# The first expert pair gathered, transposed and contracted in column halves, with dummy products in two waits and one more far block on TensorE

## What was changed

It has six parts.

- In routing, the first column half of pair 0 is transposed inside the contraction of the second half, and copied out by ScalarE alone; the gate and up products of blocks 0 to 3 use it, with the second half's transposes between blocks 1 and 2. The second half is copied to SBUF by ScalarE instead of VectorE.
- Because blocks 0 to 3 are now channels 0 to 511, the gate and up weights of pair 0 are loaded with each partition's channels in two runs of 4 KB instead of one of 8 KB, and a second copy of the gain in this order is loaded (`gain_first`).
- The products with which VectorE makes `pair_mix` come after pair 0's hidden values instead of before; `s_pm` is signalled twice.
- Six dummy products on zeros stand ahead of the first transposes, and five on the identity ahead of the first projection.
- Twelve dummy products (bf16, 512 columns) stand between the halves of pair 15's gate and up products.
- The other far block of the last token block in layer 1 goes through TensorE too (`far_diag` has two matrices), and VectorE's `far_rows(1, 3, ks=(0,))` is gone.

Renumbered waits on signals and the merged small-vector tile are cut from the diff.

```diff
@@ -86,11 +86,11 @@
         psum_row = mix[:, 320:384]
         coef = mix[:, 384:448]
         gains = sb("gains", 4 * KD)
+        gain_first = sb("gain_first", LAYERS * KD)
         r_bias = sb("r_bias", LAYERS * 36)
         w_r = sb("w_r", KD * 36)
-        b_s = sb("b_s", 4)
-        q_gain = sb("q_gain", 1)
-        k_gain = sb("k_gain", 2)
+        vectors = sb("b_s_and_head_gains", 8)
+        b_s, q_gain, k_gain = vectors[:, 0:4], vectors[:, 4:5], vectors[:, 5:7]
         kc_gain = mix[:, 256:320]
         pe = mix[:, 320:352]
         ssq = sb("ssq", 4 * NB)
...
@@ -179,13 +179,16 @@
         spill = spill_t[:, :].rearrange("p (g t) -> p g t", g=4)
         pool_b = R[:, 7168:8192]
         pool_sc = R[:, 6144:7168]
-        far_diag = TMP[:, 0:P]
+        far_diag = TMP[:, 0:2 * P].rearrange("p (k t) -> p k t", k=2)
         gain_v = gains[:, :].rearrange("p (n k) -> p n k", n=4)
+        gain_f = gain_first[:, :].rearrange("p (l k) -> p l k", l=LAYERS)
         zeros = TMP[:, 0:1024]
         wg_rows = t["w_exp_gate"].rearrange("l g e (p k) f -> (l g e) p (k f)", k=KD)
         wu_rows = t["w_exp_up"].rearrange("l g e (p k) f -> (l g e) p (k f)", k=KD)
+        wg_first, wu_first = [t[name].rearrange("l g e (h p k) f -> (l g e) p h (k f)", h=2, k=4)
+                              for name in ("w_exp_gate", "w_exp_up")]
         wd_rows = t["w_exp_down"].rearrange("l g e (p j) d -> (l g e) p (j d)", j=2)
...
@@ -478,6 +481,12 @@
                 s = SLOTS[l][i % 3]
                 e = l * NE + 2 * i
                 c = slice(1024 * h, 1024 * h + 1024)
+                if i == 0:
+
+                    for m, rows in enumerate((wg_first, wu_first)):
+                        sp.dma_start(gu[s][:, h, m, :].rearrange("p (h n) -> p h n", h=2),
+                                     rows[e + h:e + h + 1].rearrange("a p h f -> p (a h) f")).then_inc(s_gul[h][s], 16)
+                    return
                 if i not in HALVED:
                     for m, rows in enumerate((wg_rows, wu_rows)):
                         if m not in ms:
...
@@ -533,6 +542,9 @@
             for n in (1, 2, 3):
                 load_gain(n).then_inc(s_small, 16)
+            for l in range(LAYERS):
+                sp.dma_start(gain_f[:, l, :].rearrange("p (h k) -> p h k", h=2),
+                             t["ffn_norm"][l].rearrange("(h p k) -> p h k", h=2, k=4)).then_inc(s_small, 16)
             rb = r_bias[:, :].rearrange("p (l c) -> p l c", l=LAYERS)
             sp.dma_start(rb[:, :, 0:4], t["b_router_group"].unsqueeze(0).to_broadcast([P, LAYERS, 4])).then_inc(s_small, 16)
             sp.dma_start(rb[:, :, 4:36], t["b_router_expert"].rearrange("l g e -> l (g e)").unsqueeze(0)
...
@@ -845,8 +857,10 @@
                         scale_pool_weights(i - 13)
                 if l == 1:
                     pool.wait_ge(s_xp, pair(l, 14))
-                    g.tensor_tensor(far_diag, ident[:, :], far_weight[:, 7:8].to_broadcast([P, P]), ALU.mult)\
-                     .then_inc(s_fp, 1)
+                    for k in range(2):
+                        ins = g.tensor_tensor(far_diag[:, k], ident[:, :], far_weight[:, 4 * k + 3:4 * k + 4]
+                                              .to_broadcast([P, P]), ALU.mult)
+                    ins.then_inc(s_fp, 1)
                 for k in range(2):
                     pool.wait_ge(s_yo[k], 16 * store_fill(l, 14 - k))
                 pool.sem_inc(s_all, 1)
...
@@ -1124,13 +1138,19 @@
                 act.wait_ge(s_fh, 3 * l + 1)
                 a.activation(xg[0][:, 0:512], bank(0), ACT.Copy).then_inc(s_fr, 1)
+                act.wait_ge(s_fh, 3 * l + 2)
+                act.wait_ge(s_r5, 2 * l + 2)
+                for k in range(4):
+                    ins = a.activation(xgT[:, k, :], bank(0)[:, k * P:(k + 1) * P], ACT.Copy,
+                                       scale=gain_f[:, l, k:k + 1])
+                ins.then_inc(s_xe, 1)
                 act.wait_ge(s_fh, 3 * l + 3)
-                slots_out().then_inc(s_xe, 1)
+                a.activation(xg[0][:, 512:1024], bank(1), ACT.Copy).then_inc(s_fr, 1)
                 for i in range(MAIN):
                     act.wait_ge(s_gud, half(l, i, 1))
                     if i == 0:
-                        act.wait_ge(s_pm, l + 1)
+                        act.wait_ge(s_pm, 2 * l + 1)
                     if i:
                         act.wait_ge(s_h, pair(l, i - 1))
                     silu().then_inc(s_sil, 1)
...
@@ -1586,8 +1606,9 @@
                 link(ve.scalar_tensor_tensor(rt["B"], bank(7)[:, 0:NE], float(TILE), over0[:, :], ALU.mult, ALU.add))
                 link(tt(v3(rt["ge"]), v3(rt["ge"]), bc(rt["B"], 1, [P, NB, NE]), ALU.mult))
                 link(tt(rt["A"], rt["A"], rt["ge"], ALU.add))
-                link(tt(rt["pS"].rearrange("p (c n) -> p c n", c=2), rt["O"].rearrange("p (c n) -> p c n", c=2),
-                        bc(rt["A"], 1, [P, 2, 128]), ALU.mult))
+                tt(rt["pS"].rearrange("p (c n) -> p c n", c=2), rt["O"].rearrange("p (c n) -> p c n", c=2),
+                   bc(rt["A"], 1, [P, 2, 128]), ALU.mult).then_inc(s_r5, 1)
+                dve.wait_ge(s_r5, 2 * l + 2)
                 link(ve.tensor_reduce(rt["sl"], rt["pS"].rearrange("p (a e) -> p a e", e=NE), AX, ALU.add))
                 link(ve.tensor_copy(rt["sli"], rt["sl"]))
                 ve.tensor_single_scalar(rt["pc"], rt["sli"], 7, ALU.logical_shift_right)
...
@@ -1603,8 +1624,6 @@
                 tt(OC, bc(OCh, 2, [P, 8, 2, PAIRS]), bc(tok, 3, [P, 8, 2, PAIRS]), ALU.mult)
                 tt(OA, bc(col128[:, :], 1, [P, 8, P]), bc(rt["pm"], 2, [P, 8, P]), ALU.is_equal).then_inc(s_r7, 1)
-                dve.wait_ge(s_fh, 3 * l + 2)
-                ve.tensor_copy(xg[0][:, 512:1024], bank(1)).then_inc(s_fr, 1)
                 dve.wait_ge(s_r8, l + 1)
                 link(ve.tensor_scalar(rt["tge"], bank(4)[:, 0:PAIRS], float(SEQ) - EMPTY, -float(SEQ), ALU.is_ge, ALU.mult))
...
@@ -1613,7 +1632,8 @@
                 ve.tensor_scalar(scatter_at[:, :], bank(4)[:, 0:PAIRS], EMPTY, None, ALU.add)
                 dve.wait_ge(s_xp, pair(l, 0))
-                slots_out(n).then_inc(s_xe, 1)
+                tt(xgT[:, 4:8, :], bank(1).rearrange("p (k t) -> p k t", k=4),
+                   bc(gain_f[:, l, 4:8], 2, [P, 4, P]), ALU.mult).then_inc(s_xe, 1)
                 dve.wait_ge(s_r2, l + 1)
                 e2 = rt["expo"][:, 16:20]
                 ve.tensor_reduce(rt["sE"], rt["expo"][:, 0:16].rearrange("p (b n) -> p b n", b=NB), AX, ALU.add)
...
@@ -1635,8 +1655,11 @@
                 ve.tensor_copy(over_tab[0:1, MAX_OVER:MAX_OVER + 1], rt["nsr"][0:1, :])
                 link(ve.tensor_scalar(rt["is_last"], rt["pc"], float(MAIN - 1), None, ALU.is_equal))
                 link(tt(last_weight, weight, rt["is_last"], ALU.mult))
-                tt(far_weight, weight, last_weight, ALU.subtract)
-
+                tt(far_weight, weight, last_weight, ALU.subtract).then_inc(s_pm, 1)
+
+            def mix_pair():
+
+                OA = rt["OA"].rearrange("p (a n) -> p a n", a=8)
                 pm = pair_mix.rearrange("p (b n) -> p b n", b=NB)
                 for b in range(NB):
                     ins = ve.tensor_scalar(pm[:, b, :], OA[:, b, :], last_weight[:, b:b + 1], None, ALU.mult)
...
@@ -1668,6 +1691,8 @@
                     if i + 1 < MAIN and i != OV:
                         dve.wait_ge(s_xp, pair(l, i + 1))
                         slots_out(n).then_inc(s_xe, 1)
+                    if i == 0:
+                        mix_pair()
                     if 1 <= i <= MAIN - 2 and i != OV + 1:
                         rows_out(i - 1)
                     if i == OV:
...
@@ -1737,7 +1762,6 @@
                     ve.scalar_tensor_tensor(x3[:, 2, :], YL[:, 1, 2, :], far_weight[:, 6:7], x3[:, 2, :],
                                             ALU.mult, ALU.add).then_inc(s_x3, 1)
                 if b == 2:
-                    far_rows(1, 3, ks=(0,))
                     dve.wait_ge(s_fp, 2)
                 for h in range(2):
                     last_rows(1, b, h)
...
@@ -1815,7 +1837,13 @@
             def kv_rows(kind):
                 return lambda b: kv_at(kind, b)
+            pe_.wait_ge(s_const, 1)
+            for _ in range(6):
+                mm(bank(7)[:, 0:P], zeros[:, 0:P], zeros[:, P:2 * P], start=True, stop=True)
+            pe_.wait_ge(s_const, 2)
             x_transpose(0)
+            for _ in range(5):
+                mm(bank(7)[:, 0:P], ident[:, :], ident[:, :], start=True, stop=True)
             project(0, 0)
             x_transpose(1)
             x_transpose(2)
...
@@ -2047,6 +2075,13 @@
             logits(0, 2)
             logits(0, 3)
+            def first_slots(h):
+
+                xv = xg[0][:, 512 * h:512 * h + 512].rearrange("p (c k) -> p k c", k=4)
+                for k in range(4):
+                    ins = te.transpose(bank(h)[:, k * P:(k + 1) * P], xv[:, k, :], ident[:, :])
```

(51 more changed lines are left out.)

## The computation

```python
for layer in range(2):
    if layer % 2 == 0:
        proj = jnp.einsum('bsd,de->bse', rms_norm(x, mix_norm_even[0]), w_in[0])
        ...                                   # gMLP gating (ya), sparse attention (yb)
        x = x + jnp.einsum('bse,ed->bsd', jnp.concatenate([ya, yb], axis=-1), w_out[0])
    else:
        x = x + multiscale_pool(rms_norm(x, mix_norm_odd[0]), w_pool[0], b_pool[0], pool_scale[0])
    x = x + hierarchical_moe(rms_norm(x, ffn_norm[layer]), ...)

def hierarchical_moe(xn, ...):
    ...                                       # combine: top-1 group, top-2 experts in it, softmax weights
    for g in range(4):                        # 4 groups of 8 experts, 1024 -> 256 -> 1024
        h = silu(einsum('bsd,edf->bsef', xn, w_gate[g])) * einsum('bsd,edf->bsef', xn, w_up[g])
        y = y + einsum('bsef,efd->bsd', h * combine[:, :, g, :, None], w_down[g])
    return y
```

## Baseline

| | before |
|---|---|
| median of 3 runs | 838.71 us (837.7 to 839.01) |
| profiled execution, its own time | 838.77 us |
| span of its profile | 837.0 us |
| TensorE matmul busy | 771.8 us (92%) |
| VectorE, ScalarE, GpSimd busy | 254.2, 247.8, 100.7 us |
| DMA | 256.61 MB, mean 307 GB/s |
| chain that ended last | PE 79%, DMA 8%, DVE 4%, ACT 3%, DMA issue on SyncE 3% |

### Its profile

The page is one execution under the profiler, slowest core; times in us unless marked ns, Lnnn a source line. Parts: engine busy times, 40 slices in busy tenths (PEclk is TensorE's granted clock), DMA queues, the critical chain, the costliest instruction groups (busy, mean ns, idle before and its releaser), DMA issues.

```text
span 837.0 us, 10189 instructions
## 1 busy us (share of the span) xinstructions
PE 771.8 (92%) x3886; PEld 365.6 (44%) x3889; DVE 254.2 (30%) x588; ACT 247.8 (30%) x592; POOL 100.7 (12%) x167
## 2 busy tenths in 40 slices
PE   7999999989999999999997998899899999797976
PEld 5544544555555563433333333289333333232322
DVE  1011517675554164111111011263811111111106
ACT  4321346464443531211111121265122112111112
POOL 3000000000000001213322003140010111101011
PEclk9999999999999999999998999999999999899999
DMA  7897225123000686999999999998999999999996
GB/s 270 239 278 310 102 50 226 60 98 95 1 1 1 236 324 238 416 417 421 415 421 420 418 413 416 406 421 352 396 378 419 418 420 420 422 418 421 414 400 274
DMA packets 78025, 256.61 MB, mean 307 GB/s; under 512 B 28033, under 2 KB 29569, under 8 KB 58264
## 3 DMA queue, kind: packets, MB, share of 16 engines
q1 hardware_dynamic: 69336, 240.12, 73.7%
q0 software_dynamic: 8640, 15.83, 5.0%
HBM read 245.35 MB, written 26.21 MB: 324 GB/s over the span
## 4 chain that ended last, share of the span: by engine, by line
PE 79%; DMA 8%; DVE 4%; ACT 3%; SPq 3%; issue 3%; DVEq 0%; POOLq 0%; ACTq 0%
PE ps L2101 24%; PE ps L1802 12%; PE ps L2118 11%; PE ps L1961 7%; PE ps L2095 3%; DMA w_pair<-in_w_exp_up_dram 3%; PE ps L1871 3%; DMA rest<-in_w_exp_down_dram 3%; PE ps L2019 3%; PE ps L1883 2%; PE ps L2028 2%; PE ps L2067 2%; PE ps L1782 2%; PE ps L2260 2%; SPq L489 1%
## 5 line engine op out<-in xcount | busy, mean ns | idle before, releaser
L2101 PE MATMUL ps<-w_pair,tmp 128*64 128x512 f32 x704 | 166.3, 626 | 23.8 <-issue 9.7
L2101 PEld LDWEIGHTS ps<-w_pair,tmp 128*64 128x64 f32 x704 | 52.8, 144 | 123.2 <-issue 107.7
L1802 PE MATMUL ps<-w_pair,norm 128*128 128x512 f32 (+1 forms) x256 | 100.2, 551 | 1.8 <-ACT norm L937 1.8
L1239 DVE TENSOR_TENSOR tmp<-tmp,ps 128x256 f32<-128x256 f32 x32 | 13.5, 421 | 257.2 <-ACT tmp L1112 257.2
L1112 ACT ACTIVATE tmp<-ps 128x256 f32<-128x256 f32 x32 | 12.3, 383 | 241.8 <-PE ps L2101 241.8
L2101 PE MATMUL ps<-norm,tmp 128*64 128x512 f32 x320 | 71.3, 596 | 2.8 <-ACT tmp L1107 1.8
L2118 PE MATMUL ps<-w_pair,tmp 128*64 128x512 f32 x296 | 69.9, 598 | 3.6 <-ACT tmp L1115 2.0
L1802 PEld LDWEIGHTS ps<-w_pair,norm 128*128 128x128 f32 x256 | 49.1, 194 | 49.7 <-issue 46.4
L796 POOL DMA_INDIRECT expert_rows<-tmp x30 | 30.1, 1003 | 283.5 <-DVE tmp L1661 259.0
L790 POOL DMA_INDIRECT tmp<-norm_rows,tmp x30 | 30.8, 1026 | 234.7 <-DVE tmp L1611 187.0
L1661 DVE COPY tmp<-ps 128x512 f32<-128x512 f32 x30 | 20.7, 692 | 93.0 <-PE ps L2118 93.0
(11 more groups left out here) (265 smaller groups left out, 887.2 us busy)
## 6 DMA issues: line engine op xcount, KB each, us to landing
w_pair<-in_w_exp_gate_dram SPq DMA_DIRECT2D x40, 1024.0 KB, 19.3
w_pair<-in_w_exp_up_dram SPq DMA_DIRECT2D x40, 1024.0 KB, 21.5
w_pair<-in_w_exp_down_dram SPq DMA_DIRECT2D x32, 1024.0 KB, 21.2
rest<-in_w_exp_down_dram SPq DMA_DIRECT2D x24, 1024.0 KB, 6.3
norm<-in_w_exp_up_dram SPq DMA_DIRECT2D x20, 1024.0 KB
norm<-in_w_exp_gate_dram SPq DMA_DIRECT2D x20, 1024.0 KB
w_pair<-in_w_in_dram SPq DMA_DIRECT2D x4, 2048.0 KB, 13.7
norm<-expert_rows SPq DMA_DIRECT2D x16, 512.0 KB, 8.4
```

The costliest lines, as they stand in the source:

```text
L1239: return ve.tensor_tensor(out, in0, in1, op)
L1802: ins = mm(bank(4 + i % 4)[:, 0:n], xT[:, k, b * P:(b + 1) * P], w[:, k, :], start=(k == 0), stop=(k == KD - 1))
L2101: ins = mm(bank(2)[64 * a:64 * a + 64, :], xgT[:, k, 64 * a:64 * a + 64], gu[w][:, a, :, k * FE:(k + 1) * FE], start=(k == 0), stop=(k == ...
```

## Forecast, written ahead of the run

It took TensorE's routing chain, which releases the DMA weight stream, and VectorE's gapless end as bounds; 1.1 + 0.9 + 1.4 + 1.0 + 1.5 = 5.9 us, 5.5 kept: 838.7 - 5.5 = 833.2 us, range 830.7 to 836.6.

## On the chip

Change in run time: -0.8%.

The changed kernel took 831.28 us (median of 4 runs, 830.24 to 831.92) against 838.21 us (836.83 to 839.01) for the kernel before on the same chip: 6.9 us less, a ratio of 0.992 with a 95% interval of 0.9908 to 0.9933. The prediction, 833.2 us, held within its range of 830.7 to 836.6.

What follows compares the result with a forecast made beforehand.

Steps and rivals of the forecast that it cites:

- the last wait: Pair 15, between its halves: dummies fill the idle gap, so the second half runs faster; 1.4 us counted in layer 0.
- the first pair: Routing, first expert pair: transposing one column half inside the contraction removes idle time; 1.1 us in layer 0, 0.9 in layer 1.
- the start: Kernel start: the first eight transposes and first projection get faster; 1.5 us taken of 2.3, since a load may hold it.
- the 0.4 that it dropped: Whole kernel: the terms summed to 5.9 us, but the forecast subtracted 5.5, keeping nearly all as later stages run in series.
- Routing sets the start of the weight stream: Routing: the first pair's products free the slots that the DMA refills, so an earlier first pair moves the whole stream forward.
- Layer 1 counts as well: Layer 1 routing: the earlier first pair takes 0.9 us off, less than layer 0's 1.1, as the DMA had other loads queued.
- The far block moved to TensorE: End of layer 1: the 2.47 us block opening VectorE's chain moves to TensorE; together with the faster second half, 1.0 us.
- the two added products of 0.86 us: End of layer 1, TensorE: they mostly use up the faster half; outlasting VectorE was part of the slower case, 840.5 us.

## Afterwards

### Why the prediction was right, and where its terms were off

The main cause of the gain is the first expert pair in column halves. Without it, and with the other three parts, the kernel took 834.02 us against 831.28 for the changed one; with it alone 835.34 against 838.04 for the kernel before. That is 2.7 us both ways, of 6.9 in all. It covers the split transposes, the split loads and the later making of `pair_mix` together; no run takes these apart. Taking out the other parts one at a time cost 2.15 us (dummies at the start, 833.43 us), 1.5 us (far block on TensorE, 832.78 us) and 0.7 us (dummies in pair 15, 832.01 us). The four sum to 7.1 us; by their ratios to the kernel before they are 2.8, 2.5, 0.3 and 0.8 us, about 6.5. So they add up nearly without overlap, but each difference is uncertain by one to two microseconds, and only for the halves do the intervals with and without the part not meet.

The total came out within 2 us of the forecast partly by luck: the forecast had the last wait too large and the first pair and the start too small, and these errors offset each other. It also kept 5.5 of the 5.9 us of its sum without a row for the 0.4 that it dropped, while the parts measured one by one come to 6.5 to 7.1.

- **Routing sets the start of the weight stream: right.** The forecast was that a first pair finished earlier moves the whole stream of weights forward, by 1.1 us in layer 0 and 0.9 in layer 1. The traces show 1.0 us in each between the contraction's first product and the end of pair 0's gate and up products (17.4 to 16.4 us in layer 0, at equal clock), made of the idle time between transposes, copies and products, as predicted. How much of it the stream carries to the layer's end can be read where the first half of pair 15 begins, as it waits for its weights in all eight profiles. This table has the us from the contraction's first product to there:

| kernel | layer 0 | layer 1 |
|---|---|---|
| kernel before | 214.4 | 213.7 |
| before, with the dummies of pair 15 | 214.3 | 212.1 |
| changed, without the halves | 214.0 | 214.3, low clock |
| changed | 213.4 | 212.7, low clock |
| changed, without the dummies at the start | 213.5 | 211.2 |
| changed, far block on VectorE | 213.1 | 210.9 |
| changed, without the dummies of pair 15 | 214.6, low clock | 211.8 |
| before, with the halves | 213.5 | 212.0 |

"Low clock" marks a contraction that ran about 1.6 us slower in that profile. At equal clock the halves give 0.9 us in layer 0, where the two groups (214.0 to 214.4 and 213.1 to 213.5) don't meet. Pair 3's first load was issued 1.8 us earlier against the contraction (12.3 to 10.4 us), since the first quarter's products now go ahead of four transposes, but of that only these 0.9 us reach pair 15. In layer 1 it is 1.4 us by the means, from values that lie 1.6 us apart in kernels with the same code there. Together this is 2.3 us, between the 2.0 forecast and the 2.7 by which the times differ; the rest is within the spread of the runs.
- **Layer 1 counts as well: right, its size uncertain.** The doubt was that the DMA has loads queued there. With the halves taken out, the scatter of pair 14's rows in layer 1 came 2.5 us later, 1.33 of it already there when that layer's contraction began, so layer 1 gave 1.1 us of its own in these two profiles; the table's means give 1.4.
- **The last wait: oversized, and its reason fails.** The forecast took it that the second half of pair 15 runs at low clock after the wait, 5.35 us against 3.65, and that dummies bring back 1.4 us in layer 0. In the profile of the kernel before it did so in both layers. But in two kernels without those dummies it ran at 3.65 us in both layers, after waits of 1.80 and 1.85 us in layer 0 and 2.71 and 2.74 in layer 1, where the kernel before had 2.43 and 2.72. So the wait alone doesn't decide the clock, and one profile was taken for the rule. What decides it here stays open: each kernel has one profile, so it isn't shown that the kernel before falls to the low clock there each time. The Trainium skill (TensorE: Matmul & The Clock Gate, "Part 1: The HAM clock gate") states that the monitor behind this clock runs freely and doesn't start anew with a kernel; by that, the same wait may end at either level, and the trace agrees: 2.72 us of idle led to 5.35 and 2.74 us to 3.65. And the dummies have a cost. The forecast took 1.4 of the 1.7 us for layer 0 and gave the idle gap as 2.7 us, which is layer 1's; layer 0's was 2.43, and twelve dummies take up to 2.77. In layer 0 of all five kernels with these dummies the second half began 6.28 or 6.29 us after the first and waited for no weights; without them it began 6.09 us after it in the kernel before and 5.51 and 5.46 in the other two. So they hold it back by 0.2 to 0.8 us and save 1.7 only where the clock would have been low. They were worth 0.7 us when taken out and 1.2 when added alone (interval 0.1 to 2.3).
- **The far block moved to TensorE: right in size, 1.0 predicted for the end of layer 1, 1.1 in the traces.** VectorE has an unbroken chain there, opened by rows read back from DRAM; the block of 2.47 us, which was said to open it, stands inside it. In four profiles with the block on VectorE, 8.73 or 8.74 us passed from the first of these additions to the last four; in four with it on TensorE 7.65 or 7.66. The times show less clearly what this is worth (1.5 us by the medians, 0.3 by the ratios). The forecast missed what stops it from being 2.47: VectorE then waits 1.33 us for GpSimd's addition to the rows of token block 2. It also feared the two added products of 0.86 us; TensorE's last product ended at 825.46 us, and VectorE's last of four additions started at about 825.6, so they were just in time.
- **The start: undersized, and one part of it mostly didn't happen.** 1.5 us were predicted of 2.3 possible, as a load might hold the start up. The first projection went from 5.45 us to 4.04, but the eight first transposes took 1.92 us against 1.95: six products on zeros ahead of them did not bring them to the 1.04 of later ones (in one of the four profiles with these dummies they took 1.45). The second projection began 1.2 us earlier than in the kernel before. Without these dummies the changed kernel took 2.15 us longer. The kernel before is a mild case of a start without them: the first projection took 5.45 us in two of the four profiles without dummies and 6.28 and 6.38 in the others, and 4.04 in all four with them. By the means of four, the second projection began 2.0 us earlier with dummies (14.2 against 16.2 us), so the term was sized from one profile.

The difference of the two profiles, 7.5 us of span, could mislead. 1.6 us of it arise between 268 and 278 us of the kernel before, where the diff touches nothing: the kernel before had a low clock stretch there, in windows (engines as before, then granted clock, DMA share, GB/s)

```profile
270.00:275.00 5.00, 3.15 (x34) 2.67 (x32) 1.48 (x4) 0.81 (x1) 0.00 (x0) 0.85 0.00 0
275.00:280.00 5.00, 5.00 (x30) 3.39 (x27) 0.69 (x1) 2.80 (x5) 0.00 (x0) 0.81 0.33 105
```

and the changed kernel with only the far block put back on VectorE, a part that runs 550 us later, has it too:

```profile
270.00:275.00 5.00, 3.15 (x30) 2.79 (x28) 0.98 (x4) 0.81 (x1) 0.00 (x0) 0.78 0.00 0
275.00:280.00 5.00, 5.00 (x27) 3.06 (x24) 0.69 (x1) 3.33 (x5) 0.00 (x0) 0.88 0.40 125
```

The changed kernel shows 1.00 in both windows. Three of the eight profiles have the stretch, one with the dummies at the start and two without, so it isn't shown to belong to any part of the change. In turn the changed kernel has a low clock stretch of its own, in the contraction of layer 1, whose first ten product instructions took 6.40 us (2.97 and 3.43) against 4.82 (1.98 and 2.84) in the kernel without the dummies of pair 15: 1.6 us the other way.

### What to carry to other kernels

Where a queue of loads is released by the first products of a stage, look for a split of the chain that leads to them: half of the data transposed and multiplied while the other half is still being made was worth 2.7 us here, more than any other part, because the weight stream then runs without a pause to the end of the layer (405 to 422 GB/s in the slices of the changed kernel's page from 332 us to 539 us). Count the gain at the end of the stream and not at its first load, which was issued 1.8 us earlier for 0.9 us at pair 15. Before a wait is filled with dummies for the clock's sake, look at more than one profile, as a low clock stretch after a wait may stand elsewhere in the next kernel, and see that the dummies end before the data comes: here they ended up to 0.8 us after it. And when a block is moved off an engine at the end, look for what that engine waits for next; of 2.47 us taken from VectorE, 1.33 came back as a wait.

### What the runs showed of the hardware

- The 128x1024 addition with two SBUF operands that takes VectorE 1.28 to 1.30 us by itself took 2.46 us when GpSimd's addition ran beside it (823.12 to 825.47 in the kernel with the far block on VectorE), while GpSimd took 2.35 us with VectorE beside it and 2.35 us in the changed kernel, where VectorE was idle for the second half of it. GpSimd had begun first, and only VectorE paid: 825.47 and 1.28 give 826.75, and it ended at 826.54. The Trainium skill (SBUF — State Buffer, "SBUF: two separate sides") says that the two engines' shared ports are held by one of them for a whole instruction and the other is blocked; the trace agrees with it to 0.2 us. In the changed kernel the same time shows as a wait of 1.33 us.
- Low clock stretches in the middle of the kernel came and went between kernels that differ in a few small products. Between 440 and 455 and between 720 and 735 us every kernel had one, in or right behind the first products after an idle of TensorE of 3.72 to 3.78 us and of 3.46 to 3.54 us; near 275, 300, 530, 585 and 812 us some had one and some had not. The mean granted clock was 0.979 in the profile of the kernel before and between 0.98 and 0.984 in all others. Over the 35 runs of the kernel before that stood beside the experiments it went from 0.971 (839.74 us) to 0.984 (835.57 us), so these stretches also change from run to run of one kernel.
- Six 128-column products on zeros at 1.83 us did not lift the clock for transposes that began at 4.55 or 4.56 us (1.91 or 1.92 us in three profiles and 1.45 in a fourth, against 1.94 or 1.95 without), yet with five more behind those the first projection ran at 4.04 us from its first product in all four.
